# Attention of a two-layer block: which engine rounds the exponentials and which makes their remainders, and when a head's output is formed

## The diff under test

ScalarE now rounds the exponentials of all units; before, VectorE rounded those of units 1, 4 and the last of each head. For those three units VectorE now makes the remainder, which GpSimd made for all units before. TensorE waits for a semaphore of its own for these three. A head's output stands one unit later in VectorE's order: units 2 and 4 of the next head, after 1 and 3. ScalarE's inverse sums stay at units 0 and 2.

```diff
-                [((h + 1) * UH + 1 + 2 * i, 3, "output", h, i) for h in range(HEADS) for i in range(1 + ctx)])
+                [((h + 1) * UH + 2 + 2 * i, 3, "output", h, i) for h in range(HEADS) for i in range(1 + ctx)])
...
                     def values(g):
                         h, j = g // UH, g % UH
-                        past(pe, p_split, psp_0, g + 1)
+                        if on_dve(g):
+                            pe.wait_ge(p_rest.sem, rest_0 + rests[g + 1])
+                        else:
+                            pe.wait_ge(p_split.sem, psp_0 + g + 1 - rests[g + 1])
...
                         act.activation(PF[g % PB], ps[:, 2 + g % 2, :], ACT.Exp).then_inc(p_ready.sem, 1)
-                        if on_dve(g):
-                            return
                         past(act, p_ready, p_0, g + 1)
                         act.activation(PH[g % PB][:, :], PF[g % PB], ACT.Copy).then_inc(p_rounded.sem, 1)
...
-                    def rounded(g):
+                    def rest(g):
                         if g >= LAST or not on_dve(g):
                             return
-                        past(dve, p_ready, p_0, g + 1)
-                        past(dve, pv_done, pv_0, g + 1 - PB)
-                        dve.tensor_copy(PH[g % PB][:, :], PF[g % PB]).then_inc(p_cast.sem, 1)
+                        past(dve, p_rounded, pr_0, g + 1)
+                        dve.tensor_tensor(PL[g % PB][:, :], PF[g % PB], PH[g % PB][:, :].bitcast(F32),
+                                          ALU.subtract).then_inc(p_rest.sem, 1)
...
                     def rest(g):
-                        if g >= LAST:
+                        if g >= LAST or on_dve(g):
                             return
-                        if on_dve(g):
-                            pool.wait_ge(p_cast.sem, pc_0 + casts[g + 1])
-                        else:
-                            pool.wait_ge(p_rounded.sem, pr_0 + g + 1 - casts[g + 1])
+                        pool.wait_ge(p_rounded.sem, pr_0 + g + 1)
                         pool.tensor_tensor(PL[g % PB][:, :], PF[g % PB], PH[g % PB][:, :].bitcast(F32),
                                            ALU.subtract).then_inc(p_split.sem, 1)
```

## The program it belongs to

```python
def attend(q, k, v):
    def block(qi):
        s = jnp.einsum("bqkgd,btkd->bkgqt", qi, k).astype(jnp.float32)
        w = jax.nn.softmax(s, axis=-1).astype(v.dtype)
        return jnp.einsum("bkgqt,btkd->bqkgd", w, v)
...
kv_all = (jnp.concatenate([kv_c[0], kv_x[0]], axis=1), ...)
mix_x = mixer(p_x, kv_all, lw, rope)
...
if not last:
    mix_c = mixer(p_c, kv_c, lw, None)
```

## Where the time went without the edit

| what | value |
|---|---|
| time, median of 3 runs | 3270.1 us (3264.45 to 3272.95) |
| the profiled execution's own time | 3268.88 us |
| its span in the profile | 3267.6 us |
| TensorE (PE) busy | 3066.6 us, 94% |
| VectorE (DVE) busy | 2046.0 us, 63% |
| ScalarE (ACT) busy | 1041.7 us, 32% |
| GpSimd (POOL) busy | 968.5 us, 30% |
| first remainder of P to the last, first layer and second layer together | 284.5 to 1833.0 us, 208 units |

### Profiler output for the unedited kernel

The page is one execution under the profiler, slowest core; times in us unless marked ns, Lnnn a source line. Parts: engine busy times, 40 slices in busy tenths (PEclk is TensorE's granted clock), DMA queues, the critical chain, the costliest instruction groups (busy, mean ns, idle before and its releaser), DMA issues.

```text
span 3267.6 us, 39112 instructions
## 1 busy us (share of the span) xinstructions
PE 3066.6 (94%) x15672; PEld 2494.6 (76%) x15672; DVE 2046.0 (63%) x3036; ACT 1041.7 (32%) x1809; POOL 968.5 (30%) x742
## 2 busy tenths in 40 slices
PE   8999989999999999999899899989999987889988
PEld 5977767888578888879676677578888976677777
DVE  4756876555665555574568555656757676677574
ACT  3135773000231111232257400232233125521373
POOL 2004776453210000001058677300002035632121
PEclk9999999999999999999999999999999999999989
DMA  7501003343321212115101266332221220023200
GB/s 239 169 23 30 11 30 100 108 109 109 127 78 52 78 52 78 52 44 168 52 1 40 78 163 182 136 121 103 90 91 52 91 94 27 14 71 110 77 5 26
DMA packets 206932, 267.80 MB, mean 82 GB/s; under 512 B 29360, under 2 KB 133760, under 8 KB 206112
## 3 DMA queue, kind: packets, MB, share of 16 engines
q1 hardware_dynamic: 204672, 265.30, 25.4%
q10 hardware_dynamic: 2080, 0.01, 0.0%
HBM read 254.65 MB, written 10.52 MB: 81 GB/s over the span
## 4 chain that ended last, share of the span: by engine, by line
PE 36%; DVE 7%; ACT 3%; POOL 2%; issue 2%; DMA 1%; SPq 0%; DVEq 0%; POOLq 0%; ACTq 0%
PE ps L380 14%; PE ps L2089 5%; PE ps L2099 5%; PE ps L2603 2%; PE ps L1392 2%; PE ps L1375 1%; PE ps L1345 1%; PE ps L733 1%; PE ps L1157 1%; DVE stat L675 1%; POOL p_lo L3280 1%; PE ps L3023 1%; DVE w_lo L412 0%; DMA U<-w_o_dram 0%; PE ps L1332 0%
## 5 line engine op out<-in xcount | busy, mean ns | idle before, releaser
L775 POOL TENSOR_TENSOR ht_lo<-HT,ht_hi 128x1024 fp32r<-128x1024 f32 x28 | 69.5, 2486 | 964.4 <-DVE X L728 575.9
L2089 PE MATMUL ps<-ht_hi,w_hi 128*128 128x512 f32 (+1 forms) x832 | 285.5, 343 | 11.2 <-POOL ht_lo L775 9.1
L2089 PE MATMUL ps<-ht_hi,w_lo 128*128 128x512 f32 (+1 forms) x832 | 284.4, 342 | 0.0
L2089 PE MATMUL ps<-ht_lo,w_hi 128*128 128x512 f32 (+1 forms) x832 | 284.4, 342 | 0.0
L2099 PE MATMUL ps<-w_hi,a_hi 128*128 128x512 f32 x640 | 250.7, 392 | 4.3 <-DVE a_lo L2224 4.3
L2099 PE MATMUL ps<-w_lo,a_hi 128*128 128x512 f32 x640 | 249.6, 390 | 0.0
L2099 PE MATMUL ps<-w_hi,a_lo 128*128 128x512 f32 x640 | 249.4, 390 | 0.0
L380 PE MATMUL ps<-w_lo,ht_hi 128*128 128x320 f32 (+2 forms) x800 | 244.6, 306 | 0.0
L613 DVE SCALAR_TENSOR_TENSOR U<-U,stat 128x512 f32<-128x512 f32 x224 | 220.9, 986 | 13.0 <-DMA U<-w_ada_dram 2.9
L1560 POOL TENSOR_TENSOR p_lo<-ring,p_hi 128x512 fp32r<-128x512 f32 x156 | 200.4, 1297 | 87.2 <-DVE p_hi L1515 65.0
L380 PE MATMUL ps<-gate_ht_hi,gate_w_hi 128*128 128x512 f32 (+1 forms) x576 | 212.6, 369 | 12.1 <-POOL w_lo L1742 6.4
(11 more groups left out here) (451 smaller groups left out, 8237.2 us busy)
## 6 DMA issues: line engine op xcount, KB each, us to landing
ring<-w_dram SPq DMA_DIRECT2D x30, 2048.0 KB, 7.9
U<-w_ada_dram SPq DMA_DIRECT2D x80, 512.0 KB, 3.7
ring<-w_in_dram SPq DMA_DIRECT2D x48, 512.0 KB, 6.5
ring<-w_in_dram SPq DMA_DIRECT2D x8, 1280.0 KB, 6.3
ring<-a_w_in_dram SPq DMA_DIRECT2D x8, 1280.0 KB, 6.6
U<-w_ada_dram SPq DMA_DIRECT2D x4, 2048.0 KB, 15.3
hi_scratch<-ht_hi SPq DMA_DIRECT2D x2, 3072.0 KB, 9.0
gate_ht_hi<-hi_scratch SPq DMA_DIRECT2D x8, 768.0 KB, 4.5
```

Source lines behind the costliest of these rows:

```text
L775: pool.tensor_tensor(HT_LO[:, :, tokens], HT[:, :, tokens], HT_HI[:, :, tokens].bitcast(F32), ALU.subtract).then_inc(ht_ready.sem, 1)
L2089: last = pe.matmul(ps[:, g % 4, 0:c1 - c0], lhsT, rhs, start=(k + j == 0), stop=(k == KD - 1 and j == 2))
```

## Measured

New time over old: 1.0053, so slower.

The changed kernel takes 3287.73 us (median of 6 runs, 3285.24 to 3296.95) against 3269.89 us before: ratio 1.0053, 95% interval 1.0039 to 1.0067. It is slower by about 18 us.

The account below looks back on a forecast made before the run. TensorE was taken to set the pace, with 14 and 6 us of its holes recoverable in the two layers' late heads; half, 10 us, was counted because ScalarE becomes the nearest bound, giving 3260 us, range 3246 to 3277.

Parts of the forecast that it names:

- TensorE sets the pace: Late heads: TensorE loses 5.1 of 40 us in the first layer, 3.0 in the second, waiting on maxima and VectorE's fixed order.
- One unit later, the inverse sums are there: VectorE's order: a later output finds ScalarE's sums ready and spreads bursts; half of about 20 us, 10 us, comes back.
- the share of the gain expected there: Second layer's late heads: 7% of TensorE's time lost over roughly 85 us, so 6 us that could come back.
- The early heads leave TensorE few holes: Early heads of the attentions: TensorE has few holes there, so no effect was expected.
- VectorE gives up a rounding of 0.63 us: Three units in seven: VectorE swaps a 0.63 us rounding for a subtraction estimated at 0.69 us, so its load stays level.
- ScalarE, at about 90%, becomes the nearest bound: First layer's heads: ScalarE gains 1.9 us a head, from 30.18 to about 36 of 40 us, taking part of the gain.
- GpSimd loses 3.9 us a head: Remainders of three units per head leave GpSimd, 1.30 us each, so it loses 3.9 us per head.
- The strongest way to a slower time: Head starts: ScalarE's bursts delay exponentials, VectorE and maxima wait, 0.6 us per head over 32 heads; slower by over 0.3%: 0.16.

## Looking back

### Why the prediction was wrong

The main cause: in the first layer, the second part of a head's output was moved directly ahead of VectorE's remainder of the head's last unit, and the next row maximum stands behind both. Moving only that second part back took this attention from 228.8 to 213.6 us (211.6 us before the change); giving only that one remainder back to GpSimd, with the output late, took it to 213.9 us. Either of the two alone takes back 15 us of the 17.2 us. The price is paid by TensorE, whose idle time ahead of the scores for the maxima grew from 12.9 to 31.2 us; behind the second part alone it grew from 0.5 to 15.6 us, over the 13 heads in which further maxima follow.

How the two make 15 us together: with the second part late in the kernel before, where VectorE only rounds, the idle time behind it was 4.5 us, 4.0 us more than before. The other 11.1 us come with the remainder. It is longer than the rounding, and it collides: behind the second part, VectorE's subtraction begins while GpSimd's subtraction for another unit runs, and in 10 of 15 heads it then took 1.37 to 1.78 us and not 0.68 us. In nine of these ten TensorE's idle time grew by just what the remainder was longer than the rounding. At 0.26 us a head, by which an undisturbed subtraction is longer than the rounding there, the 13 heads make 3.4 us for the length; this estimate leaves 7.7 us for the collisions. That split comes from the traces, head by head; no run took the collisions away and left the rest. The run that was to do so, with the remainder ahead of the output, removed the collisions but made VectorE wait 30.9 us for ScalarE's rounding, met a granted clock of 0.90 against 0.99 in the first layer, and took 3339.0 us.

Point by point:

- *TensorE sets the pace, and its holes are waits for the maxima and behind them VectorE's order.* Right. The same holes grew, and when VectorE was freed of all remainders they shrank to 10.3 us.
- *One unit later, the inverse sums are there and the bursts of VectorE's list are spread differently, which gives 10 us back.* This is the step that failed. VectorE waited for the sums in the first layer 11.2 us with the output late and 11.1 us, with all else the same, at its old place. And the bursts were hardly spread: the one thing that changed in VectorE's order is that in the first layer the second part came behind one maximum and directly ahead of VectorE's work for the last unit. This made the burst ahead of the next maximum longer. The first part passes nothing, and in the second layer no order changes, so the share of the gain expected there had no ground. With the order alone the kernel took 3277.15 us, ratio 1.0019, no gain.
- *The early heads leave TensorE few holes, so nothing is to be expected there.* Wrong for a loss: from the output of the first head to that of the eighth the first layer took 97.5 us before and 107.0 us after, more than half of its 17.2 us.
- *VectorE gives up a rounding of 0.63 us and takes a subtraction of 0.69 us, so it is level.* Mis-sized. 0.63 us was a mean over roundings that ran beside a GpSimd subtraction and ones that did not; undisturbed, the rounding took 0.43 us and the subtraction 0.68 us, and 0.7 to 1.1 us more where it ran into GpSimd. In the first layer the 48 roundings took 30.5 us and the 48 remainders 41.4 us, so VectorE's list grew by 0.23 us three times a head. The exchange of roles by itself, with the output at its old place, cost 2.0 us in the first layer and 2.8 us in the second.
- *ScalarE, at about 90%, becomes the nearest bound and takes half of the gain.* Its load was sized well, but it did not set the time. In the changed kernel it was busy 32.25 of 40 us in the first layer's late heads, 81%, in heads that had become longer. With ScalarE rounding every unit and VectorE making no remainder, it was busy 90% of the first layer's attention, and the kernel took 3260.71 us, 9 us less than before.
- *GpSimd loses 3.9 us a head.* Right, but little came of it: after the change GpSimd waited 195 us for ScalarE in its larger group of remainders, and TensorE's idle time ahead of the first products with the rounded exponentials fell only from 4.2 to 1.8 us in the first layer and from 6.3 to 1.7 us in the second. With all remainders back on GpSimd, and VectorE doing nothing for the exponentials, the kernel was fastest.
- *The strongest way to a slower time, 3285 us: late exponentials from ScalarE, and VectorE standing in order with the maxima behind it.* The second half of the mechanism came true. Its trigger did not: in the changed kernel VectorE waited only 6.9 us for ScalarE's rounding before its remainders, in six waits. That the time came out near is luck. The sum itself is off, as 0.6 us over 32 heads is 19 us and makes 3289 us; and the loss was 1.1 us a head in the first layer and 0.2 us in the second.

The rounding's row in the kernel before, one line by min/median/max, would have shown the mis-sized term:

```profile
L1515 DVE CAST p_hi<-ring x68: 404/427/1478, 284.9 to 1831.2; 128x512 fp32r<-128x512 f32 x68
```

The Trainium skill's page "VectorE: DVE Perf Modes", section "The perf-mode tier table", has a float32 copy in SBUF at twice the rate of a float32 tensor_tensor. This trace agrees in direction: 0.43 us against 0.68 us for 512 columns.

### What to carry to other kernels

Read a side task's place not by what it waits for, but by what stands behind it in the same list: here the next row maximum, on which TensorE waits. Write the list out before and after; of the moves in this change, only one changed an order. When work is exchanged between engines, price it by the undisturbed duration (min or median) and look separately at what the long ones ran into. Relieve the engine whose list holds up the slowest engine: GpSimd, which this change relieved, was itself waiting for others (87.2 us in its larger group before the change). Putting a task first in such a list can be worse still when its input is not there yet: with VectorE's remainder put ahead of the output the kernel took 3339.0 us.

### What the runs showed of the hardware

Two subtractions with both inputs in SBUF, one on VectorE and one on GpSimd, did not run together at full speed, which I had not expected of a float32 subtraction on VectorE. In the changed kernel's first layer, GpSimd's remainders that no VectorE remainder overlapped took 1.27 to 1.30 us (33 of 34; one took 1.46). Where VectorE's came in first or won, GpSimd's took 1.40 to 2.06 us and VectorE's 0.67 to 0.69 us; where GpSimd's held on, VectorE's took up to 1.78 us and GpSimd's 1.28 to 1.30 us. One of the two pays and the other does not. The Trainium skill's page "SBUF — State Buffer", section "SBUF: two separate sides", says that VectorE and GpSimd share a pair of ports as an exclusive lock, also for a VectorE operation with two SBUF inputs against a GpSimd operation that reads SBUF, and that the one that starts first holds it while the other blocks. The durations agree. The starts of the records do not always: at 309.18 us VectorE went ahead although GpSimd's record begins 0.24 us earlier, and at 323.98 us, 0.19 us behind GpSimd's, it did not. Which of the two wins when they start within 0.3 us of each other this trace does not tell.

The roundings of the kernel before met GpSimd as well: behind a maximum in the first layer they took 0.41 to 1.14 us. What such a collision costs depends on its place. In the kernel before with the output late, ten roundings of unit 1 took 1.26 to 1.40 us in the first layer, and TensorE's scores had no hole behind them.

TensorE's granted clock fell behind holes. With the remainder ahead of the output, TensorE stood idle for 1.61 us up to 324.57 us and its granted clock was then 0.50 at 326 to 328 us, the 1.2 GHz level, and 1.00 again at 330 to 332 us. In the changed kernel's first layer it fell like this once, to 0.50 at 446 to 448 us, behind a hole of 1.96 us.
